# A hybrid attention and retention layer on eight cores: transposes moved off the DMA engines, the norm factor applied behind the products, score products over 64 rows

## Chip, cores and metric

The kernel runs on one Trainium2 chip, the same program on all 8 NeuronCores with other data on each. The time is the device time of the slowest core in microseconds (us). Of one execution there is a profile of every instruction and transfer of that core.

## What is computed

The input x is (4, 8192, 1024) in float32. One layer is: an RMS norm; one projection whose columns are split into attention queries, keys, values and gate, and retention queries, keys, values and gate; sliding-window attention (window 128, 8 query heads on 2 key heads of 64, with a learned sink per head); retention (4 heads, 64 wide keys, 128 wide values, chunks of 128, with rotation, a decay and a state that is carried from chunk to chunk) with a norm per head; both branches times silu of their gates; an output projection; the residual; a last RMS norm.

```python
h = rmsnorm(x, norm_g)
aq, ak, av, az, rq, rk, rv, rz = split(h @ w_in)     # 512 128 128 512 256 256 512 512
a = sliding_window_attention(aq, ak, av, sinks) * silu(az)
r = retention(rq, rk, rv, gn_g) * silu(rz)
out = rmsnorm(x + concat(a, r) @ w_out, final_g)
```

## The kernel before

Each core owns 32 chunks of 128 tokens (half a sequence), the main chunks. It first needs the retention state at their start, and makes it from the 32 chunks before them, the **prefix** (zeros on cores with a first half). The engines' programs are written out by hand, each in one fixed order with semaphore waits; SP (SyncE) issues all transfers, in one queue.

**Prefix**, chunk c. SP loads the rows (`xs`, 7 buffers of 0.5 MB). ScalarE squares them with a row sum (L612), four chunks ahead of its other work; GpSimd raises the sum to -1/2 (L1091); VectorE writes rows times this factor as bf16 (`hh`, L788). TensorE transposes them in eight pieces (L365); VectorE (L797, two chunks of three) or ScalarE (L627) evicts to `hT`; TensorE multiplies with the retention key weights (L346, 8 products of 256 columns); VectorE rotates and decays the keys of two chunks at once (L822 to L826), and TensorE adds keys' times rows (`prefix_state`, L381, 4 products of 512 columns) in PSUM. In between SP brings 16 weight pieces of 0.66 MB through three staging buffers, every second chunk; ScalarE casts them, and VectorE centres the retention value weights. At the end the accumulated sum (`Gbf`) is transposed (L550) and multiplied with the value weights (L558) to the first state `Sst`.

**Main chunks.** In block t the program of TensorE is: scores(t) (L474: keys of one block, 128 rows of which 64 are zeros, `kTa[slot][g]`, with the queries `aqT`, 4 products of 512 columns); project(t+1) (queries, keys and values, retention queries and keys, retention values, and two products for a bound of the norms); retention_scores(t) (L484), state(t) (L518); gates(t+1); values(t) (L495); retention_out(t) (L508, L510); output(t-2) (L540, 16 products of 512 columns). All PSUM banks rotate by `ring_bank`, and each product waits for the operation that empties its bank. ScalarE has the exponentials (L683), squares, copies of queries, values and retention values out of PSUM, the tanh of the gates (L677), and the normalized rows of chunk t+3 (L621). VectorE has the rotation, the keys' copies (L847), gates (L859), denominators, mixtures (L922, L951), residual (L960) and the final scaling (`finish`, L970). GpSimd has the window masks (L1110) and three small powers, one of them `ypow` (L1125) for finish.

Three DMA transposes a block run in SP's queue: `hh` of chunk t+3 to `hT` (L285), the rotated queries and keys `qkp` to `qkT` (L291), and `mix` to `mixT` (L297). After the last block the mixture is transposed by TensorE (L593) and evicted by VectorE (L1060).

## Time and profile before

| | |
|---|---|
| median of three runs | 657.73 us (656.84 to 657.81) |
| the profiled execution | 654.2 us; span of its slowest core 652.7 us |
| spans of the cores | 648.6 to 652.7 us |
| busy: TensorE, VectorE, ScalarE, GpSimd | 586.6, 480.5, 380.4, 195.4 us |
| mean granted TensorE clock | 0.978 of full (core 0) |

The span runs from a core's first to its last instruction; the execution's time has 1.5 us more. Busy time is the union of an engine's instructions. A product's own row (379 ns for 512 columns) is longer than its step in a stream, as products are pipelined.

### The profile page before, as it was taken

Reading aid. Unit: us, or ns where it says so; the run is one execution under the profiler, and the core shown is the slowest. Engines: PE = TensorE matmul, PEld = TensorE weight load, DVE = VectorE, ACT = ScalarE, POOL = GpSimd, SP = SyncE. Lnnn points to the kernel's source line nnn. Section 1 sums busy time; section 2 is a strip of 40 time slices with the busy share of each in tenths; the row PEclk is TensorE's granted clock in tenths of the full one; section 3 lists DMA queues with packets and bytes.
Section 4 is the critical chain, followed back from the end, with each engine's and each line's share of the span. In section 5 each row is a group of like instructions: output and inputs, shape, how many; then the busy total and the mean of one; then the engine's idle time right before and its main releaser. Section 6 shows DMA issues by size and latency. Waiting matters only on the chain.

```text
span 652.7 us, 15618 instructions; the slowest of 8 cores (648.6 to 652.7 us)
## 1 busy us (share of the span) xinstructions
PE 586.6 (90%) x4925; PEld 360.7 (55%) x4999; DVE 480.5 (74%) x990; ACT 380.4 (58%) x664; POOL 195.4 (30%) x253
## 2 busy tenths in 40 slices
PE   0588698797899999999999999999999999999974
PEld 0356466554555556655555666655555655556631
DVE  1679887656677777877777777787777778777774
ACT  2767656468666555665555666666665665654431
POOL 3645342003222222222222333333223222222230
PEclk9989888999899999999999999999999999999996
DMA  8999996455645775555565655466575546754212
GB/s 187 346 307 313 300 297 226 153 171 133 153 104 131 138 138 146 146 134 140 133 131 130 130 131 130 130 131 144 125 142 164 141 131 136 133 114 101 71 50 97
DMA packets 122193, 102.06 MB, mean 156 GB/s; under 512 B 101376, under 2 KB 101760, under 8 KB 122112
## 3 DMA queue, kind: packets, MB, share of 16 engines
q1 hardware_dynamic: 122112, 101.06, 60.7%
q8 instruction: 42, 0.69, 0.4%
q14 instruction: 39, 0.32, 0.2%
HBM read 59.88 MB, written 16.78 MB: 117 GB/s over the span
## 4 chain that ended last, share of the span: by engine, by line
PE 80%; DVE 8%; issue 5%; DMA 4%; ACT 2%; SPq 1%; DVEq 1%; POOL 0%; POOLq 0%; ACTq 0%
PE ps L346 37%; PE ps L540 17%; PE ps L352 10%; PE ps L474 4%; DMA xs<-x_all 3%; PE ps L495 2%; PE ps L381 2%; DVE rotu L822 1%; DVE hT L797 1%; PE ps L484 1%; PE ps L438 1%; DMA qkT<-qkp 1%; PE ps L510 1%; DVE rotw L823 1%; PE ps L518 1%
## 5 line engine op out<-in xcount | busy, mean ns | idle before, releaser
L346 PE MATMUL ps<-Wa,hT 128*128 128x512 bf16 (+2 forms) x1000 | 166.1, 315 | 23.4 <-DVE hT L797 21.7
L346 PEld LDWEIGHTS ps<-Wa,hT 128*128 128x128 bf16 x1032 | 88.6, 99 | 80.1 <-issue 23.6
L683 ACT ACTIVATE PT<-ps,negC 128x1024 bf16<-128x1024 f32 x64 | 70.9, 1108 | 87.2 <-PE ps L474 87.2
L1118 POOL TENSOR_TENSOR gns<-gns,neghalf 128x4 f32<-128x4 f32 x32 | 32.5, 1016 | 291.4 <-DVE gns L946 291.4
L346 PE MATMUL ps<-Wb,hT 128*128 128x512 bf16 x511 | 115.8, 379 | 0.4 <-ACT rv L672 0.4
L540 PE MATMUL ps<-Wo,mixT 128*128 128x512 bf16 x482 | 111.8, 385 | 2.7 <-DVE mixT L1060 1.2
L1110 POOL TENSOR_SCALAR_AFFINE_SELECT PT<-PT 128x1024 bf16<-128x1024 bf16 x63 | 80.8, 1302 | 29.1 <-ACT PT L683 28.7
L540 PEld LDWEIGHTS ps<-Wo,mixT 128*128 128x128 bf16 x512 | 49.3, 99 | 56.2 <-issue 4.8
L346 PEld LDWEIGHTS ps<-Wb,hT 128*128 128x128 bf16 x512 | 48.7, 98 | 53.7 <-issue 0.8
L612 ACT ACTIVATE junk<-xs 128x1025 bf16<-128x1025 f32 x64 | 68.6, 1072 | 15.0 <-DMA xs<-x_all 13.4
L1091 POOL TENSOR_TENSOR stat<-stat,neghalf 128x1 f32<-128x1 f32 x64 | 40.2, 628 | 119.9 <-ACT junk L612 116.5
L677 ACT ACTIVATE gate<-ps 128x512 f32<-128x512 f32 x64 | 38.1, 597 | 63.0 <-PE ps L346 63.0
L822 DVE TENSOR_TENSOR rotu<-ps,tb 128x512 f32<-128x512 f32 x48 | 33.2, 692 | 50.1 <-PE ps L346 48.9
L352 PEld LDWEIGHTS ps<-hT,Wb 128*128 128x128 bf16 x1024 | 61.0, 99 | 7.4 <-issue 0.6
L352 PE MATMUL ps<-hT,Wb 128*128 128x128 bf16 x1024 | 63.6, 221 | 0.0
L970 DVE SCALAR_TENSOR_TENSOR yy<-yy,stat,fg_rep_s 128x1024 f32<-128x1024 f32 (+1 forms) x33 | 41.0, 1245 | 7.6 <-POOL stat L1125 7.6
L847 DVE CAST kTa<-ps 64x128 bf16<-64x128 f32 x66 | 19.1, 289 | 35.8 <-PE ps L346 34.6
L859 DVE SCALAR_TENSOR_TENSOR gate<-gate,ps 128x512 f32<-128x512 f32 x64 | 43.4, 678 | 1.7 <-ACT gate L677 1.7
L960 DVE TENSOR_TENSOR yy<-ps,xs 128x512 f32<-128x512 f32 x64 | 41.0, 681 | 3.0 <-PE ps L540 3.0
L711 ACT ACTIVATE junk<-yy 128x1025 bf16<-128x1025 f32 x32 | 33.8, 1058 | 13.0 <-DVE yy L960 13.0
L474 PE MATMUL ps<-aqT,kTa 128*128 128x512 bf16 x127 | 33.7, 383 | 5.3 <-DVE mix L922 4.8
L672 ACT ACTIVATE rv<-ps 128x512 bf16<-128x512 f32 x32 | 19.1, 597 | 27.3 <-PE ps L346 27.3
(118 smaller groups left out, 913.2 us busy)
## 6 DMA issues: line engine op xcount, KB each, us to landing
xs<-x_all SPq DMA_DIRECT2D x64, 512.0 KB, 8.0
out<-yy SPq DMA_DIRECT2D x31, 512.0 KB, 2.9
wstage<-w_r SPq DMA_DIRECT2D x16, 640.0 KB, 9.2
tb<-tabs SPq DMA_DIRECT2D x32, 256.0 KB, 4.0
wstage<-w_o SPq DMA_DIRECT2D x8, 512.0 KB, 4.4
wstage<-w_k SPq DMA_DIRECT2D x2, 512.0 KB, 7.3
gate<-cs_pre SPq DMA_DIRECT2D x2, 512.0 KB, 11.8
fg_rep_s<-fg_rep SPq DMA_DIRECT2D x1, 512.0 KB, 9.7
```

Of the source, the lines that this page charges most:

```text
L346: last = e.matmul(out, lhsT=hT[c % 2][:, kb * 128:(kb + 1) * 128], rhs=W[:, kb, w0:w0 + n], start=(kb == 0), stop=(kb == 7))
L352: last = e.matmul(out, lhsT=W[:, kb, w0:w0 + 128], rhs=hT[c % 2][:, kb * 128:(kb + 1) * 128], start=(kb == 0), stop=(kb == 7))
L474: last = e.matmul(b, lhsT=kTa[slot][g][:], rhs=aqT[m % 2][:], start=not masked, stop=True)
L540: last = e.matmul(b, lhsT=mixT[m % 2][:, kb * 128:(kb + 1) * 128], rhs=Wo[:, kb, half * 512:(half + 1) * 512], start=(kb == 0), stop=(kb = ...
L612: e.activation(out=junk[:, 0:D + 1], in_=xs[sx][:, 0:D + 1], func=AF.Square, accum_out=stat[st][:, 0:1]).then_inc(s["sqx"], 1)
L683: e.activation(out=PT[m % 2][blk][:], in_=two(pairs(m)[blk]), func=AF.Exp, bias=negC[m % 2][:, 0:1], scale=ATT_SCALE).then_inc(s["exp0"] i ...
L822: e.tensor_tensor(out=u4, in0=src, in1=cC.unsqueeze(2).to_broadcast([128, 8, 2, 32]), op=ALU.mult).then_inc(s["rotu"], 1)
L859: e.scalar_tensor_tensor(out=o, in0=o, scalar=1.0, in1=ring_bank(j, 6 + gi), op0=ALU.add, op1=ALU.mult).then_inc(s["gaz"] if gi == 0 else ...
L960: e.tensor_tensor(out=yy[m % 2][:, half * 512:(half + 1) * 512], in0=ring_bank(m + 3, 8 + half), in1=xs[(NP + m) % NX][:, half * 512:(half ...
L970: e.scalar_tensor_tensor(out=y[:, a:z], in0=y[:, a:z], scalar=stat2[m % 2][:, 2:3], in1=fg_rep[:, a:z], op0=ALU.mult, op1=ALU.mult).then_i ...
L1091: e.tensor_tensor(out=st[:, 2:3], in0=st[:, 0:1], in1=neghalf[:, 0:1], op=ALU.pow).then_inc(s["rstd"], 1)
L1110: e.affine_select(out=p, in_=p, pattern=[[0, 8], [-sgn, 128]], compare_op=op, fill=0.0, base=0, channel_multiplier=sgn).then_inc(s["sel"], 1)
```

## The change

The DMA transposes go. For the main chunks the host passes the rows a second time, transposed (`x_t`, float32); SP loads them (`load_xT`) and GpSimd casts them to `hT` (`transposed_rows`). They are not normalized: the norm factor r is applied behind the products, by a tile `Rb` with the factor along the columns for attention queries and keys (VectorE, `evict_queries`, `evict_keys`; r goes to DRAM and comes back broadcast, `store_r`, `load_r`), as ScalarE's scale for values and tanh, by GpSimd in the rotation table (`scaled_table`), and in two VectorE operations for the gates. `qkp` is half as wide and is transposed by TensorE (`query_key_transposes`), as is `mix` (`mix_transposes`); ScalarE evicts both. Keys lie in one tile of 128 rows and the score products take rows 0 to 63 and 64 to 127 of it and of the queries. The retention output takes the state for two heads in one product. GpSimd decays the state ahead (`decayed_state`), VectorE adds.

In the prefix VectorE copies raw rows to bf16 without waiting for the factor, whose square goes into the key table (`norm_squared`, `key_scale`). From chunk 6 on ScalarE evicts every second chunk and VectorE the others. The rotation and the value weights are split over two chunks. Weight pieces come in another order, two in five chunks, 12 of 16 by the prefix' end; constants come later; x0 comes first. The first state and scores(0) come ahead of the retention queries and the gates of chunk 0, and project(1) behind them. The cast of the output weights moves into blocks 0 to 2. In the tail the last mixture is transposed and multiplied by halves, and the last two output tiles use staging buffers.

```diff
-A_RV, A_AK, A_AV, A_RQ, A_RK = 0, 512, 640, 768, 1024
-B_AQ, B_AZ, B_RZ = 0, 512, 1024
+A_RV, A_AK, A_AV, A_AQ = 0, 512, 640, 768
+B_AZ, B_RZ, B_RQ, B_RK = 0, 512, 1024, 1280
...
     def hte_dve(c):
-        return c % 3 != 2
+        return c < 6 or c % 2 == 0
...
+    def piece_after(c):
+
+        return 2 + (c - 5) // 5 * 2 + (c % 5 == 3) if c >= 5 and c % 5 in (1, 3) else None
...
+        def store_r(c):
+
+            n = c - NP + 1
+            w.wait_ge(s["rstd"], n + 1)
+            e.dma_start(out=r_d[n:n + 1, :].rearrange("o t -> t o"), in_=r_col(c)).then_inc(s[f"rs{n % 2}"], 16)
+
+        def load_r(c):
+
+            n = c - NP + 1
+            w.wait_ge(s[f"rs{n % 2}"], 16 * (n // 2 + 1))
+            if n >= 3:
+                w.wait_ge(s["kT"], (n - 2))
+            e.dma_start(out=Rb[n % 3][:, :], in_=r_d[n:n + 1, :].partition_broadcast(128)).then_inc(s[f"rl{n % 3}"], 16)
...
-        for c in range(2, 5):
+        load_cs(0)
+        for c in range(2, NP + 2):
             load_x(c)
-        load_w(2)
-        nw = 3
-        for c in range(5, NP + NPE):
-            load_x(c)
-            if c % 2 == 0 and nw < 18:
-                load_w(nw)
...
-            if c == 12:
-                e.dma_start(out=gate_all[:, 1024:2048], in_=cs_d[:, 1024:2048]).then_inc(s["cs1"], 16)
-            if c == 28:
...
-        while nw < 20:
-            load_w(nw)
-            nw += 1
+            if piece_after(c) is not None:
...
+            if c == NP - 3:
+                load_xT(NP)
+        store_r(NP - 1)
+        load_r(NP - 1)
+        store_r(NP)
+        load_r(NP)
+        load_w(14)
         load_tb(NP)
+        load_w(15)
+        load_xT(NP + 1)
+        load_w(16)
+        store_r(NP + 1)
+        load_w(17)
+        for i, (t, d) in ((2, (cdtab, cd_d)), (3, (masks, msk_d)), (4, (causal, cz_d))):
+            e.dma_start(out=t[:, :], in_=d[:, :]).then_inc(s[f"late{i}"], 16)
+        load_r(NP + 1)
...
-            e.dma_start_transpose(out=hT[c % 2][:].rearrange("p (k t) -> p k t", k=8), in_=hh(c)[:]).then_inc(s[f"th{c % 2}"], 16)
...
-            e.dma_start_transpose(out=qkT[m % 2][:], in_=qkp[m % 2]).then_inc(s[f"tq{m % 2}"], 16)
...
-            e.dma_start_transpose(out=mixT[m % 2][:].rearrange("p (k t) -> p k t", k=8), in_=mix[m % 2][:]).then_inc(
-                s[f"tm{m % 2}"], 16)
...
             if t + 4 < NM:
                 load_x(NP + t + 4)
             if t + 3 < NM:
+                load_xT(NP + t + 3)
                 load_tb(NP + t + 3)
-            if t + 1 < NM:
-                qk_transposed(t + 1)
+                store_r(NP + t + 3)
             if t >= 3:
                 store(t - 3)
             if t + 3 < NM:
-                rows_transposed(NP + t + 3)
+                load_r(NP + t + 3)
+            if t < 2:
+                for n in range(21 + 3 * t, min(24 + 3 * t, 26)):
+                    load_w(n)
         store(NM - 3)
...
+        def mix_transposes(m, b):
+            w.wait_ge(s["mixr"], m + 1)
+            w.wait_ge(s["rotw"], NP // 2 + min(m + 3, NM))
+            if m == NM - 2:
...
+            for kb in range(8):
+                last = e.transpose(pb[:, kb * 128:(kb + 1) * 128], mix[m % 2][:, kb * 128:(kb + 1) * 128], ident_bf[:])
+            last.then_inc(s["mt"], 1)
+
...
+        def query_key_transposes(j):
+            p = ring_bank(9).bitcast(BF16)
+            w.wait_ge(s["qkb"], NP // 2 + j + 1)
+            w.wait_ge(s["Mk"], j + 2)
+            for i in range(4):
+                last = e.transpose(p[:, i * 128:(i + 1) * 128], qkp[j % 2][:, i * 128:(i + 1) * 128], ident_bf[:])
+            last.then_inc(s["qkt"], 1)
...
                 for g in range(2):
-                    b = bank[first + g]
                     if masked:
-                        e.matmul(b, lhsT=ident_bf[:], rhs=masks[:], start=True, stop=False)
-                    last = e.matmul(b, lhsT=kTa[slot][g][:], rhs=aqT[m % 2][:], start=not masked, stop=True)
+                        e.matmul(bank[first + g], lhsT=ident_bf[:], rhs=masks[:], start=True, stop=False)
+                for g in range(2):
+                    h = slice(g * 64, (g + 1) * 64)
+                    last = e.matmul(bank[first + g], lhsT=kTa[slot][h, :], rhs=aqT[m % 2][h, :], start=not masked, stop=True)
                 last.then_inc(s["sc0"] if blk == 0 else s["sc1"], 1)
...
+            w.wait_ge(s["sbf"], 2 * (m + 1))
             for j in range(2):
+                both = b.rearrange("p (r j e) -> p j r e", r=2, j=2)[:, j]
+                e.matmul(both, lhsT=qT[m % 2][:, j, :], rhs=Sbf[m % 2][:, j, :, :], start=True, stop=False, skip_group_check=True)
                 for r in range(2):
                     q = r * 2 + j
-                    o = b[:, q * 128:(q + 1) * 128]
-                    e.matmul(o, lhsT=scD[m % 2][:, q * 128:(q + 1) * 128], rhs=rv[m % 3][:, q * 128:(q + 1) * 128],
-                             start=True, stop=False)
-                    last = e.matmul(o, lhsT=qkT[m % 2][:, r * 4 + j, :], rhs=Sbf[m % 2][:, j, :], start=False, stop=True)
+                    last = e.matmul(b[:, q * 128:(q + 1) * 128], lhsT=scD[m % 2][:, q * 128:(q + 1) * 128],
+                                    rhs=rv[m % 3][:, q * 128:(q + 1) * 128], start=False, stop=True, skip_group_check=True)
...
             for j in range(2):
-                for r in range(2):
-                    q = r * 2 + j
-                    last = e.matmul(b[:, j * 128:(j + 1) * 128],
-                                    lhsT=qkp[m % 2][:, r * 512 + (2 + j) * 128:r * 512 + (3 + j) * 128],
-                                    rhs=rv[m % 3][:, q * 128:(q + 1) * 128], start=(r == 0), stop=(r == 1))
+                last = e.matmul(b[:, j * 256:(j + 1) * 256], lhsT=qkp[m % 2][:, (2 + j) * 128:(3 + j) * 128],
+                                rhs=rv[m % 3][:].rearrange("p (r j e) -> p j r e", r=2, j=2)[:, j], start=True, stop=True)
...
 
+        out_banks = (ring_bank(10), ring_bank(11))
         project(0)
         for c in range(NP - 3, NP):
             prefix_state(c)
+        first_state_transposes()
+        first_state()
+        scores(0)
+        queries_keys(0)
         gates(0)
-        first_state_transposes()
-        for t in range(NM):
-            if t == 0:
-                project(1)
-                first_state()
-                scores(0)
-            else:
+        query_key_transposes(0)
+        for t in range(NM - 1):
+            if t > 0:
                 scores(t)
-                if t + 1 < NM:
-                    project(t + 1)
+            project(t + 1)
             retention_scores(t)
-            if t < NM - 1:
-                state(t)
-                gates(t + 1)
-            else:
-                output(NM - 3)
+            state(t)
+            if t >= 1:
+                mix_transposes(t - 1, ring_bank(6))
+            gates(t + 1)
             values(t)
             retention_out(t)
-            if 2 <= t < NM - 1:
-                output(t - 2)
-        output(NM - 2)
+            query_key_transposes(t + 1)
+            if t >= 2:
+                output(t - 2, out_banks)
         m = NM - 1
-        w.wait_ge(s["mixr"], NM)
-        pb = bank[3].bitcast(BF16)
-        for kb in range(8):
-            last = e.transpose(pb[:, kb * 128:(kb + 1) * 128], mix[m % 2][:, kb * 128:(kb + 1) * 128], ident_bf[:])
-        last.then_inc(s["mt"], 1)
-        output(NM - 1)
+        scores(m)
+        retention_scores(m)
+        mix_transposes(m - 1, ring_bank(6))
+        output(m - 2, (ring_bank(0), ring_bank(1)))
+        values(m)
...
+        def evict_queries_keys(j):
+            w.wait_ge(s["qkt"], j + 1)
+            if j >= 2:
+                w.wait_ge(s["orr"], j - 1)
+            p = ring_bank(9).bitcast(BF16).rearrange("p (a t) -> p a t", t=128)
+            if j == 0:
+                w.wait_ge(s["setup"], 1)
+            e.activation(out=qT[j % 2][:], in_=p[:, 0:2, :], func=AF.Copy).then_inc(s["qkTe"], 1)
+            for r in range(2):
+                h = slice(r * 64, (r + 1) * 64)
+                e.activation(out=kTp[j % 2][h, r, :, :], in_=p[h, 2:4, :], func=AF.Copy).then_inc(s["qkTe"], 1)
...
+            w.wait_ge(s[f"xl{c % NX}"], 16 * (c // NX + 1))
             if c >= NHS:
                 w.wait_ge(s["g"], c - NHS + 1)
-            e.tensor_scalar(out=hh(c)[:], in0=xs[c % NX][:, 0:D], scalar1=stat[c % 4][:, 2:3], scalar2=None,
-                            op0=ALU.mult).then_inc(s["hh_d"], 1)
+            e.tensor_copy(out=hh(c)[:], in_=xs[c % NX][:, 0:D]).then_inc(s["hh_d"], 1)
...
+        def key_scale(p):
+
...
+        def evict_queries(j):
+            w.wait_ge(s["aq"], j + 1)
+            w.wait_ge(s[f"rl{(j + 1) % 3}"], 16 * ((j + 1) // 3 + 1))
+            if j >= 2:
+                w.wait_ge(s["sc1"], j - 1)
+            e.tensor_tensor(out=aqT[j % 2][:].rearrange("p (j t) -> p j t", j=4),
+                            in0=ring_bank(0).rearrange("p (j t) -> p j t", j=4),
+                            in1=Rb[(j + 1) % 3][:].unsqueeze(1).to_broadcast([128, 4, 128]), op=ALU.mult).then_inc(s["aqT"], 1)
 
         def evict_keys(c, b):
-            for g in range(2):
-                e.tensor_copy(out=kTa[c % NKV][g][g * 64:(g + 1) * 64, :], in_=b[g * 64:(g + 1) * 64, 0:128]).then_inc(s["kT"], 1)
-
+            n = c - NP + 1
+            w.wait_ge(s[f"rl{n % 3}"], 16 * (n // 3 + 1))
+            if n >= 1:
+                w.wait_ge(s["akav"], n)
+            if n >= NKV:
+                w.wait_ge(s["sc1"], n - NKV + 1)
+            e.tensor_tensor(out=kTa[c % NKV][:], in0=b[:, 0:128], in1=Rb[n % 3][:], op=ALU.mult).then_inc(s["kT"], 1)
...
-                                   in1=b[:, j * 128:(j + 1) * 128], op0=ALU.mult, op1=ALU.add).then_inc(s["sst"], 1)
+            w.wait_ge(s["sbf"], 2 * (m + 1))
+            w.wait_ge(s["sdec"], m + 1)
+            e.tensor_tensor(out=Sst[h, :, :], in0=Sdec[h, :, :], in1=kv[h, :, r, :], op=ALU.add).then_inc(s["sst"], 1)
...
+        def decayed_state(m):
+            if m == 0:
+                w.wait_ge(s["late2"], 16)
+                w.wait_ge(s["s0"], 2)
+            else:
+                w.wait_ge(s["sst"], 2 * m)
+            e.tensor_tensor(out=Sdec[:], in0=Sst[:], in1=cdtab[:].rearrange("p (j x) -> p j x", j=2), op=ALU.mult).then_inc(s["sdec"], 1)
+
+        def scaled_table(j):
+
+            c = NP + j
+            w.wait_ge(s[f"tl{tbx(c)}"], 16 * (j // NTB + 1))
+            w.wait_ge(s["rstd"], j + 2)
+            e.tensor_scalar(out=tb[tbx(c)], in0=tb[tbx(c)], scalar1=r_col(c), scalar2=None, op0=ALU.mult).then_inc(s["tbr"], 1)
+
+        def transposed_rows(c):
+            m = c - NP
+            w.wait_ge(s[f"xt{m % 2}"], 16 * (m // 2 + 1))
+            if m < 2:
+                w.wait_ge(s["kp"], NP - 1 + m)
+                if m == 1:
+                    w.wait_ge(s["akav_p"], 1)
+            else:
+                w.wait_ge(s["rz"], m - 1)
+            e.tensor_copy(out=hT[c % 2][:], in_=xT[m % 2]).then_inc(s["hTc"], 1)
```

## Rows read from the trace of the kernel before

**Rows 1.** Busy time by stages: us, engines' busy us (instructions), PEclk, DMA share, GB/s.
```profile
15.00:117.90 102.90, 76.41 (x615) 54.95 (x626) 82.39 (x140) 68.74 (x111) 44.80 (x66) 0.93 0.90 287
117.90:187.50 69.60, 61.36 (x529) 38.08 (x537) 41.95 (x98) 42.59 (x70) 10.42 (x11) 0.98 0.57 152
187.50:623.10 435.60, 432.65 (x3698) 260.49 (x3752) 338.16 (x729) 259.45 (x470) 129.05 (x138) 1.00 0.57 131
623.10:652.60 29.50, 16.16 (x88) 7.16 (x86) 15.94 (x24) 7.28 (x12) 6.75 (x8) 0.81 0.23 81
```
**Rows 2.** The chain of waits in one steady block: start us, us, what.
```profile
234.18 0.86 PE ps L474 x4
...
241.90 3.45 PE ps L346 x16
...
246.34 3.40 PE ps L540 x15
249.74 0.86 PE ps L474 x4
```
**Rows 3.** Transfers from 20 to 105 us.
```profile
DMA packets 7330, 26.62 MB, mean 313 GB/s; under 512 B 1072, under 2 KB 1328, under 8 KB 7320
...
q1 hardware_dynamic: 7320, 26.51, 97.3%
```
**Rows 4.** Timeline of TensorE, first and last (32nd) keys of the prefix: start us, us, what.
```profile
22.80 1.86 PE L346 MATMUL ps<-Wa,hT 128*128 128x256 bf16 x8 [2.06 <-DVE hT L797]
...
117.87 1.03 PE L346 MATMUL ps<-Wa,hT 128*128 128x256 bf16 x8 [2.46 <-DVE hT L797]
```
**Rows 5.** Timeline of ScalarE, squares of row tiles x31 and x32.
```profile
102.53 1.06 ACT L612 ACTIVATE junk<-xs 128x1025 bf16<-128x1025 f32 x1 [1.14 <-DMA xs<-x_all]
...
104.31 1.06 ACT L612 ACTIVATE junk<-xs 128x1025 bf16<-128x1025 f32 x1 [0.62 <-DMA xs<-x_all]
```
**Rows 6.** Waits of TensorE from 117.9 to 187.5 us: total us, times, longest.
```profile
PE ps L474 <- DVE mix L922: 4.8, 2, 2.5
PE ps L346 <- DVE hT L797: 2.5, 1, 2.5
```
**Rows 7.** Groups of the whole span by form: busy us, mean ns | idle before.
```profile
L1110 POOL TENSOR_SCALAR_AFFINE_SELECT PT<-PT 128x1024 bf16<-128x1024 bf16 x63 | 80.8, 1302 | 29.1 <-ACT PT L683 28.7 <-issue 0.3
...
L621 ACT ACTIVATE hh<-xs,stat 128x1024 bf16<-128x1024 f32 x30 | 34.2, 1139 | 1.3 <-POOL stat L1091 1.3
...
L474 PE MATMUL ps<-aqT,kTa 128*128 128x512 bf16 x127 | 33.7, 383 | 5.3 <-DVE mix L922 4.8 <-DVE Sst L1023 0.3
...
L1103 POOL TENSOR_TENSOR tb<-gate,dkt 128x256 f32<-128x256 f32 x32 | 21.7, 697 | 0.0
...
L847 DVE CAST kTa<-ps 64x128 bf16<-64x128 f32 x66 | 19.1, 289 | 35.8 <-PE ps L346 34.6
L661 ACT ACTIVATE aqT<-ps 128x512 bf16<-128x512 f32 x32 | 18.9, 590 | 2.8 <-PE ps L352 2.6
...
L474 PEld LDWEIGHTS ps<-aqT,kTa 128*128 128x128 bf16 x128 | 12.2, 98 | 20.6 <-issue 6.8
...
L627 ACT ACTIVATE hT<-ps 128x1024 bf16<-128x1024 bf16 x11 | 11.2, 1020 | 20.6 <-PE ps L365 20.6
```
**Rows 8.** The chain of waits in the transition, sixteen transposes of the first state.
```profile
135.37 0.89 PE ps L550 x16
```
**Rows 9.** Timeline of VectorE behind the value products of a steady block.
```profile
246.01 0.17 DVE L902 TENSOR_TENSOR den<-ps,esk 128x8 f32<-128x8 f32 x1 [0.40 <-PE ps L495]
...
248.79 0.68 DVE L859 SCALAR_TENSOR_TENSOR gate<-gate,ps 128x512 f32<-128x512 f32 x1
```
**Rows 10.** Timeline of the tail.
```profile
637.82 0.75 PE L593 MATMUL ps<-ident_bf_s,mix 128*128 128x128 bf16 x8 [3.46 <-DVE mix L951]
...
639.72 6.19 PE L540 MATMUL ps<-Wo,mixT 128*128 128x512 bf16 x16 [1.15 <-DVE mixT L1060]
...
648.86 1.41 DVE L970 SCALAR_TENSOR_TENSOR yy<-yy,stat,fg_rep_s 128x512 f32<-128x512 f32 x2 [2.15 <-POOL stat L1125]
```

638 lines of the change are left out of this document (380 added, 258 removed).

## The prediction

> **What bounds the kernel now.** I read the table by stages first [rows 1]; the reader is to see four stretches with four limits. From 187.5 to 623.1 us, 28 like blocks, TensorE is busy for 432.65 of 435.6 us; VectorE (338.2), ScalarE (259.5) and GpSimd (129.1) have room. There only TensorE's own work counts: one block takes from one score product to the next, 249.74 - 234.18 = 15.56 us [rows 2]. In the prefix (15 to 117.9 us) TensorE does 76.4 us of work in 102.9, while the transfers hold the DMA engines for 97% of the time at 313 GB/s [rows 3]: bytes are the limit. The transition to the steady blocks has 69.6 - 61.4 = 8.2 us without TensorE work, and the tail is 29.5 us long with 16.2 us of it.
>
> **The prefix, bytes.** Ahead of the last prefix row tile x31 the queue now carries 14 of the 16 mixed weight pieces (0.655 MB each) and all late constants. After the change it carries 10 pieces; cdtab, masks, causal and fg_rep (together 1.05 MB) come later, and one transposed row tile (0.52 MB) comes earlier. That is 2.62 + 1.05 - 0.52 = 3.15 MB less; at 313 GB/s x31 lands 10.1 us sooner. ScalarE waits for x31 until 102.53 [rows 5], so it lands at 92.4.
>
> **The prefix, what follows the last tile.** The keys of chunk 31 start at 117.87 [rows 4], 15.4 us behind x31. ScalarE squares rows four chunks ahead and evicts in the same order, so its wait for rows holds up evictions; that stays. What goes is the reciprocal root of GpSimd ahead of the rows, and the long VectorE stretch of a rotation and a weight piece in one. Worked out: x32 lands one piece and one tile (1.18 MB, 3.8 us) after x31, at 96.2; its square ends at 97.4, chunk 29 is evicted by 98.4; the chunks then go by TensorE's own pace, 0.86 (state, 4 of 512 columns at 3.45 / 16 = 0.216, [rows 2]) + 0.45 (transposes, 8 at 0.0556, [rows 8]) + 0.88 (keys, 8 of 256 columns, about half of 0.216 each) = 2.2 us each; the transposes of 31 end at 101.6, its eviction by ScalarE (1.02 us, [rows 7]) at 102.8, and its keys start at 103. Gain: 15. VectorE hides behind this: for two chunks it has two raw copies (1.4), one eviction instead of four in three chunks (0.6), the rotation (2.1), half a weight piece (0.9) and two small new operations (0.4), 5.4 us or 2.7 per chunk; 31 of them from 14 us on end at 98. This cover is thin. If the engines keep today's step, (117.87 - 22.80) / 31 = 3.07 us a chunk [rows 4], the keys come at 14 + 95 = 109 and the gain is 9. The other end is 20, when the lag is all pace.
>
> **The transition.** Added: three times four query and key transposes and two times eight of the mixture, 28 x 0.0556 = 1.6 us. New waits: the first state is now copied, transposed and multiplied with nothing of project(1) or gates(0) beneath it (about 1.4 us of copies exposed), and project(1) waits for grz behind gates(0) (tanh and gate, 1.4 us). Gone: the 2.5 us behind the last hT eviction, and 0.9 us for the squared queries. Two waits for the mixture, 4.8 us, stay, as blocks 0 and 1 still have no output product over them [rows 6]. Net +1. The norm factor's way through DRAM (store_r, then load_r) makes SP wait twice around the end of the prefix, and behind it stand four weight pieces, the last one also behind ScalarE's cast of piece 14. I follow them: the last piece is cast at about 119.5 and needed at 119.3. So this is covered, barely; each us that it is late is a us.
>
> **A steady block, TensorE.** Added: 12 transposes. Sixteen of them ran back to back in 0.89 us [rows 8], 0.0556 each, the pace of any 128-column product: +0.67. The state and output products of the retention keep their columns and lose four instructions, at some 2.3 ns each: -0.01. The score products (4 of 512 columns) now take 0.86 us [rows 2]. Each uses half the rows of the array, neighbours use different halves and write different banks. No row of before has such a product. Lower bound: each pair runs at once, 0.43. Upper bound: no overlap, 0.86. Going from full products to half ones and back may have to empty the array twice: nothing at best; at worst the whole of what a product takes beyond its pace, 379 - 216 = 163 ns, and a weight load of 98 ns [rows 7], 0.26 each, 0.52 for both. I take the pairs as overlapping and the switches at the middle, 0.26: the scores then cost 0.69, a saving of 0.17. Block: +0.67 - 0.17 - 0.01 = +0.49, times 28: +13.6 us.
>
> The Trainium skill, TensorEngine Tiling (Array Packing), Key Properties, has it that different tiles load and multiply in parallel, and that changing the tiling mode drains the engine. By its first half alone the block would grow by 0.24, with its second half by what the drain costs; no run here shows either so far.
>
> **A steady block, the other engines.** VectorE gains the query eviction (0.61 by its 512-column neighbours) and loses one of two key evictions (0.29, [rows 7]); state adds are of 64 rows and 256 columns: 12.1 becomes about 12.6 of 16.05. Its path that comes closest: from the last value product to the second gate 249.47 - 246.01 = 3.5 us [rows 9], then project may start; TensorE needs 0.44 + 0.22 + 3.45 + 0.69 = 4.8 for what lies between. Slack 1.3. ScalarE loses the rows (1.14) and the query copy (0.59), gains the mixture eviction (1.02, all [rows 7]) and four small copies (0.3 to 0.4 each): 9.3 becomes 10.3. GpSimd has 4.6 now and gains the cast of the transposed rows, the table times the factor, and the decayed state. The cast has no row: 1.3 like the select over as many elements, 2.8 at the rate of its two-input products (0.70 for 256, [rows 7]); table 0.7 to 1.4; state 0.7. Sum 7.3 to 9.5 of 16.05. Behind the cast stands ypow, and VectorE's finish waits for that, with about 0.9 us to spare before denominator; at the slow end the block loses up to 0.5. On SP three transposes go and a transposed-row load, store_r and load_r come. store_r waits for rstd; behind it are a store, load_r and the next row loads, needed two blocks later: 30 us of cover. The transfers are at 131 GB/s in this stretch [rows 1] against 313 in the prefix, so 34 GB/s more is hidden, and the transposes' disappearance gives nothing, as TensorE waits for none.
>
> **The tail.** Now the last mixture is transposed at 637.82 after 3.5 us of idle TensorE, the last output product runs 6.19 us instead of 3.45 at the lower clock (1.2 instead of 2.4 GHz), and the end comes 3.8 us after finish starts at 648.86 [rows 10]. After: the attention half is transposed and multiplied while the retention half is still being normed, so idle stretches shrink to about 1 us each. From the first score product: output(29) ends at 6.4, output(30) at 10.8, first half product 11.9 to 13.6, second 14.5 to 16.2, then VectorE (two finishes stand ahead of the residual) 18.1, square and power 20.1, end 24.0. Against 29.5: -5.5; if the clock falls all the same, -2.5.
>
> **Sum.** -15 + 1 + 13.6 - 5.5 = -5.9. The profiled execution took 654.2 us (span 652.7), so 648.3; it lies 3.5 below the median of 657.73, so a median of 651.8.
>
> **Rivals.** (a) Clean pairs: the switches cost nothing. Block +0.23, times 28 = 6.4: 644.6. For it: the columns; against: a change of shape between dependent streams. (b) The other side: the half-height products do not overlap, yet the switches drain (0.26 in all): block +0.67 + 0.26 - 0.01 = 0.92, 25.7 us, -15 + 1 + 25.7 - 5.5 = +6.2: 663.9. It decides from a block growth of 19.5 / 28 = 0.70 on. (c) Prefix step stays at 3.07 because VectorE and TensorE hand over as now: gain 9 not 15: 657.8. For it: VectorE is busy 82.4 of 102.9 us there [rows 1]. (d) The half-height products do nothing, neither overlap nor drain: block +0.66, 18.4: 656.6. (e) Transposes run at their full length, not at the pace of products: a 128-column product takes 219 ns alone, so 12 x (0.219 - 0.056) x 28 = +55: 707. The rows show 0.0556 in a stream [rows 8], so next to nothing for it.
>
> TensorE: Matmul & The Clock Gate, Part 4, of the Trainium skill gives about 275 ns for such a transpose in one kernel; the trace's sixteen in 0.89 us disagree.
>
> **Chances.** Forecast 0.42, (a) 0.22, (b) 0.14, (c) 0.12, (d) 0.09, (e) 0.01. About 0.2% (1.3 us) is what a measurement can tell from no change. Faster: forecast, (a), half of (d), a little of (c): 0.70. Same: most of (c), half of (d): 0.12. Slower: (b), (e), the bad edge of (c): 0.18. The range goes from (a) with a somewhat larger prefix gain to just short of (b): 642 to 662; the forecast's own is 647 to 657.
>
> **What would show it.** Prefix keys of chunk 31 near 103 and x31 ahead of 93; the first steady block (with an output product) ending near 174; a block period of 16.05; L474's successors starting in pairs within a few ns, with a gap before the first and after the last; TensorE busy 99% from there on; the last output products at 216 ns each. Wrong would be: a period above 16.3, TensorE waiting for hTc, qkTe or aqT in the steady blocks, weight pieces later than 120, or a granted clock below full in the blocks.

## The result, and the profile after

The changed kernel takes 971.51 us (median; 967.42 to 975.12), the kernel before 657.29 in the same job: a ratio of 1.4786, with a 95% interval of 1.4709 to 1.4862. Slower by nearly half, where 651.8 was forecast. Chance of a slower kernel on record: 0.18, and its worst case was 707.

The page of the changed kernel: busy time, granted clock and DMA share in 40 slices, the transfer queue, and the chain that ended last.
```profile
span 965.9 us, 16716 instructions; the slowest of 8 cores (946.1 to 965.9 us)
PE 659.3 (68%) x5160; PEld 394.9 (41%) x5233; DVE 504.3 (52%) x1015; ACT 428.2 (44%) x756; POOL 279.2 (29%) x314
PEclk9999767987698998978998879998896998889799
DMA  8998176413678678536676547655754766566612
q1 hardware_dynamic: 38304, 95.63, 60.1%
DMA 64%; issue 16%; SPq 11%; PE 5%; DVE 2%; ACT 1%; POOL 0%; DVEq 0%; POOLq 0%; ACTq 0%
DMA r_row<-rst 56%; DMA xs<-x_all 6%; SPq L291 3%; DMA tb<-tabs 2%; SPq L257 2%; PE ps L638 2%; SPq L302 1%; PE ps L406 1%; SPq L316 1%; SPq L267 1%; SPq L308 1%; SPq L270 1%; ACT junk L718 1%; PE ps L441 0%; SPq L365 0%
```
The line to read is the last: 56% of the chain is one transfer, `r_row<-rst`, the store of the norm factor, 512 bytes in all. TensorE, which was to be busy 99% of the time from the first steady block on, is busy for 68% of the span. The transfer queue is in use for 60% of the span though it moves 100 GB/s on the mean.

Executions in which all four cores of a die were held at a lower clock for most of the time are left out of the comparisons here and below, save for two kernels with 4-byte stores, whose cores differ in clock in every execution.

The stages, cut at 93 us, 200 and 300 (columns as in [rows 1]):
```profile
15.00:93.00 78.00, 64.17 (x538) 46.77 (x548) 71.18 (x151) 53.93 (x83) 27.07 (x31) 1.00 0.99 320
93.00:200.00 107.00, 51.17 (x415) 31.56 (x419) 33.99 (x74) 36.30 (x59) 17.88 (x20) 0.78 0.51 97
200.00:300.00 100.00, 64.51 (x505) 38.04 (x509) 45.12 (x93) 44.27 (x77) 26.61 (x30) 0.82 0.43 74
300.00:620.00 320.00, 232.85 (x1793) 136.01 (x1816) 167.38 (x335) 139.84 (x258) 100.20 (x103) 0.89 0.68 78
```
The prefix is fine: TensorE busy 64.2 of 78 us, transfers at 320 GB/s. The first store is issued at 93.3, and from there the engines fall idle. The timeline of SP's queue shows one turn of its loop:
```profile
399.43 0.40 SPq L291 DMA_DIRECT2D tb<-tabs  x1
399.92 1.27 SPq L308 DMA_DIRECT2D r_row<-rst  x1
401.28 1.09 SPq L365 DMA_DIRECT2D out<-yy  x1
423.28 0.32 SPq L316 DMA_DIRECT2D Rb<-r_row  x1
423.69 0.79 SPq L257 DMA_DIRECT2D xs<-x_all  x1
...
450.57 1.04 SPq L308 DMA_DIRECT2D r_row<-rst  x1
```
`load_r` stands at 423.28, 23.4 us behind the store that it waits for, and behind `load_r` stand the next row tile, transposed rows and table. The 33 stores come from 93.3 to 890.8 us, 24.9 us apart: that is the block now, instead of 15.56 [rows 2]. The stages of 10 us in the same stretch show that SP's wait is not all:
```profile
400.00:410.00 10.00, 8.31 (x44) 3.81 (x44) 5.11 (x11) 4.82 (x10) 0.00 (x0) 0.86 1.20 162
410.00:420.00 10.00, 2.10 (x24) 1.15 (x22) 0.00 (x0) 1.35 (x2) 0.00 (x0) 0.82 0.22 23
420.00:430.00 10.00, 4.07 (x17) 2.24 (x19) 6.10 (x14) 2.34 (x6) 3.65 (x4) 0.50 0.12 41
430.00:440.00 10.00, 9.95 (x94) 6.24 (x94) 6.20 (x12) 6.16 (x11) 7.16 (x7) 0.99 1.35 155
440.00:450.00 10.00, 8.08 (x59) 4.06 (x57) 4.35 (x13) 3.45 (x6) 0.60 (x2) 1.00 0.07 3
```
The DMA share goes over 1 (records that overlap), then nearly nothing moves for 20 us, output tile and rows included. TensorE waits 13.61 us for `scD` until 425.71. Over the whole span VectorE waits 78.0 us for `Rb` ahead of `aqT`, and ScalarE 72.5 us for `aqT`.

### The profile page after: what moved, and what is told of

Read it like the earlier page. It is cut to its first block, busy times and chain, and to the rows that moved or that the text cites. A ratio compares the mean times of both kernels' runs of the same rounds, so it can differ in the third digit from the quotient of the medians.

```text
span 965.9 us, 16716 instructions; the slowest of 8 cores (946.1 to 965.9 us)
## 1 busy us (share of the span) xinstructions
PE 659.3 (68%) x5160; PEld 394.9 (41%) x5233; DVE 504.3 (52%) x1015; ACT 428.2 (44%) x756; POOL 279.2 (29%) x314
## 4 chain that ended last, share of the span: by engine, by line
DMA 64%; issue 16%; SPq 11%; PE 5%; DVE 2%; ACT 1%; POOL 0%; DVEq 0%; POOLq 0%; ACTq 0%
DMA r_row<-rst 56%; DMA xs<-x_all 6%; SPq L291 3%; DMA tb<-tabs 2%; SPq L257 2%; PE ps L638 2%; SPq L302 1%; PE ps L406 1%; SPq L316 1%; SPq L267 1%; SPq L308 1%; SPq L270 1%; ACT junk L718 1%; PE ps L441 0%; SPq L365 0%
## 5 line engine op out<-in xcount | busy, mean ns | idle before, releaser
L406 PE MATMUL ps<-Wb,hT 128*128 128x512 bf16 (+1 forms) x993 | 216.4, 368 | 32.6 <-ACT rv L778 13.8
L406 PEld LDWEIGHTS ps<-Wb,hT 128*128 128x128 bf16 x1024 | 99.6, 102 | 123.8 <-issue 50.8
L1158 DVE SCALAR_TENSOR_TENSOR yy<-yy,stat,fg_rep_s 128x1024 f32<-128x1024 f32 x30 | 38.5, 1283 | 154.5 <-POOL stat L1352 154.5
L412 PE MATMUL ps<-hT,Wa 128*128 128x128 bf16 x1288 | 89.4, 234 | 27.5 <-issue 24.4
L412 PEld LDWEIGHTS ps<-hT,Wa 128*128 128x128 bf16 x1288 | 82.5, 106 | 39.7 <-issue 39.4
L406 PE MATMUL ps<-Wa,hT 128*128 128x128 bf16 (+1 forms) x519 | 85.4, 311 | 14.1 <-ACT sqq L760 14.1
L801 ACT ACTIVATE gate<-ps,rst 128x512 f32<-128x512 f32 x64 | 43.7, 686 | 70.3 <-PE ps L406 63.8
L1307 POOL TENSOR_SCALAR tb<-tb,rst 128x512 f32<-128x512 f32 x32 | 51.3, 1602 | 69.4 <-DMA tb<-tabs 69.3
L1024 DVE TENSOR_TENSOR aqT<-ps,Rb 128x512 bf16<-128x512 f32 x32 | 22.1, 691 | 88.7 <-DMA Rb<-r_row 78.0
L406 PEld LDWEIGHTS ps<-Wa,hT 128*128 128x128 bf16 x520 | 44.1, 104 | 46.0 <-issue 17.3
L760 ACT ACTIVATE sqq<-aqT 128x512 bf16<-128x512 bf16 x32 | 20.1, 629 | 72.6 <-DVE aqT L1024 72.5
## 6 DMA issues: line engine op xcount, KB each, us to landing
xs<-x_all SPq DMA_DIRECT2D x64, 512.0 KB, 10.3
```

The costliest lines, as they stand in the source:

```text
L406: last = e.matmul(out, lhsT=hT[c % 2][:, kb * 128:(kb + 1) * 128], rhs=W[:, kb, w0:w0 + n], start=(kb == 0), stop=(kb == 7))
L412: last = e.matmul(out, lhsT=W[:, kb, w0:w0 + 128], rhs=hT[c % 2][:, kb * 128:(kb + 1) * 128], start=(kb == 0), stop=(kb == 7))
L801: e.activation(out=gate[j % 2][:, gi * 512:(gi + 1) * 512], in_=ring_bank(7 + gi), func=AF.Tanh, scale=r_col(NP + j)).then_inc(s["tanh"], 1)
L1158: e.scalar_tensor_tensor(out=y[:, a:z], in0=y[:, a:z], scalar=stat2[m % 2][:, 2:3], in1=fg_rep[:, a:z], op0=ALU.mult, op1=ALU.mult).then_i ...
L1307: e.tensor_scalar(out=tb[tbx(c)], in0=tb[tbx(c)], scalar1=r_col(c), scalar2=None, op0=ALU.mult).then_inc(s["tbr"], 1)
```

## The experiments

Theory 1: the store of 128 pieces of 4 bytes is dear in itself and holds up the other transfers. Theory 2: the round trip on SP's in-order queue costs, whatever the pieces. Theory 3: another part of the change does.

**The store left out.**
```diff
-            e.dma_start(out=r_d[n:n + 1, :].rearrange("o t -> t o"), in_=r_col(c)).then_inc(s[f"rs{n % 2}"], 16)
+            pass
...
-            w.wait_ge(s[f"rs{n % 2}"], 16 * (n // 2 + 1))
-            e.dma_start(out=Rb[n % 3][:, :], in_=r_d[n:n + 1, :].partition_broadcast(128)).then_inc(...)
+            e.dma_start(out=Rb[n % 3][:, :], in_=cd_d[0:1, 0:128].partition_broadcast(128)).then_inc(...)
```


> The changed kernel without the store of the norm factor: load_r reads a constant row of 512 bytes instead and waits for nothing, so the attention's queries and keys are not scaled by their true factor; all other work and every other transfer stay. Theory 1 (the store of 128 pieces of 4 bytes is what is dear, by its own time and by what it holds up on the queues): the blocks fall from about 24 us to about 16, and the kernel to 635 to 660 us. Theory 2 (the round trip, store then wait then load, on SP's one queue is what is dear, whatever the pieces): the same 635 to 660. Theory 3 (another part of the change, the transposed-row loads, GpSimd's longer work or the 64-row scores, sets the 24 us): stays above 900 us.

Measured: 679.73 us (677.34 to 680.48, six executions). Theory 3 falls: 292 of the 314 us hang on the store. But 680 is above the expected 660 and above the kernel before (655.87 there). The spans of the cores in the profiled execution say why: six of eight took 647.8 to 649.5 us at a mean clock of 0.984 to 0.990, two took 673.8 and 675.8 at 0.948 and 0.940. That is a second cause, taken up below. On an undisturbed core the block is what the prediction had:
```profile
175.39 0.54 PE ps L573 x4
...
411.91 3.45 PE ps L637 x16
415.36 0.54 PE ps L573 x4
415.90 2.34 PE ps L411 x40
```
(415.36 - 175.39) / 15 = 16.00 us a block.

**The store kept, nobody waiting for it.**
```diff
         def store_r(c):
+            if n >= 4:
+                w.wait_ge(s[f"rs{n % 2}"], 16 * (n // 2 - 1))
...
         def load_r(c):
-            w.wait_ge(s[f"rs{n % 2}"], 16 * (n // 2 + 1))
-            e.dma_start(out=Rb[n % 3][:, :], in_=r_d[n:n + 1, :].partition_broadcast(128)).then_inc(...)
+            e.dma_start(out=Rb[n % 3][:, :], in_=cd_d[0:1, 0:128].partition_broadcast(128)).then_inc(...)
```


> As the kernel without the store, but the 4-byte pieces are still written, and SP waits for a write only four writes later, so there is no round trip; load_r reads the constant row (the true factor is left out). Theory 1 (the write of 128 pieces of 4 bytes itself holds up the other transfers): still far above the kernel before, 850 to 970 us. Theory 2 (only the round trip costs): 635 to 660 us, as without the store.

Measured: 816.36 us (794.92 to 844.78, three executions). Without any round trip the pieces still cost 816.4 - 679.7 = 137 us by the medians. The three executions lie 50 us apart and their cores had mean clocks from 0.88 to 0.96, so this is a rough figure, 115 to 165. All three are below the 850 at which Theory 1 had its lower edge, so it is right in kind and too high. The rest, 971.5 - 816.4 = 155 us (127 to 177), is what the wait for their landing adds.

**The round trip kept, one piece of 512 bytes.**
```diff
-            e.dma_start(out=r_d[n:n + 1, :].rearrange("o t -> t o"), in_=r_col(c)).then_inc(s[f"rs{n % 2}"], 16)
...
+            e.dma_start(out=r_d[n:n + 1, :], in_=crow[0:1, :]).then_inc(s[f"rs{n % 2}"], 16)
```


> The round trip with all its waits stays, but the store writes one piece of 512 bytes from one partition instead of 128 pieces of 4 bytes (it writes a constant, so the true factor is left out). Theory 1 (the small pieces cost): store to load falls from about 23 us to 2 to 5 us and the kernel to 635 to 665 us. Theory 2 (the round trip on SP's queue costs): still above 850 us, load_r waiting 15 us or more behind each store.

Measured: 678.66 us (678.63 to 681.25), the time without a store, with two or four cores at the lower clock in each execution. SP's queue, on core 2:
```profile
405.19 0.24 SPq L310 DMA_DIRECT2D r_row<-crow  x1
406.08 0.34 SPq L367 DMA_DIRECT2D out<-yy  x1
406.57 0.32 SPq L318 DMA_DIRECT2D Rb<-r_row  x1
```
From store to load it is 1.38 us instead of 23.4, with the same waits. Theory 2 falls: the round trip costs nothing that shows when the store is quick.

**The pieces added to the kernel before.** Four kernels write one column of 128 partitions in each of 32 blocks, waited for only at the end; they differ in how far apart the pieces lie and how long they are.
```diff
+    r_d = dram("r_row", [NM, CH], F32, kind="Internal")
...
+            e.dma_start(out=r_d[t:t + 1, :].rearrange("o t -> t o"), in_=dkt[:, t:t + 1]).then_inc(s["sc4"], 16)
```


> The kernel before, with one addition: in each of the 32 blocks SP writes one column of 128 partitions as 128 pieces of 4 bytes to memory, and nothing waits for it until the end. Theory 1 (the pieces hold up all other transfers): some 5 to 10 us more in each block, 800 to 950 us. Theory 2 (only the round trip costs): 657, no change beyond 0.5%.

> The kernel before with 128 pieces of 4 bytes written per block as in the earlier experiment, but each piece 512 bytes from the next in memory. If the pieces cost because they fall into the same short stretch of memory (512 bytes in all), the time falls back to 655 to 670. If it is their number or their being shorter than some unit, it stays at 740 or more, as with pieces side by side.

> The kernel before with 128 pieces of 512 bytes written per block (65 KB each time), as many pieces as in the earlier experiment, 128 times the bytes. If the number of pieces costs, 740 or more again; if their length of 4 bytes costs, 655 to 665, the bytes alone being 4 GB/s more.

> The kernel before with 128 pieces of 4 bytes written per block, 64 bytes apart (side by side gave 740 to 848 us, 512 bytes apart 657.6). If the stretch of memory that pieces get in each other's way in is 64 bytes or less: 657. If it is 512 bytes: eight pieces share one, and some 85% of the loss remains, above 720.

> The kernel before with 128 pieces of 4 bytes written per block, 32 bytes apart. At 64 bytes apart they cost nothing (657.9), side by side 83 us or more. If two pieces in one stretch of 64 bytes are enough to hold each other up: 680 to 750. If the stretch is 32 bytes or the pieces must touch: 657.

| pieces, 128 per block | us | the kernel before, same job |
|---|---|---|
| 4 bytes, side by side | 740.05 and 847.94 | 655.87 |
| 4 bytes, 32 bytes apart | 655.11 | 656.20 |
| 4 bytes, 64 bytes apart | 657.91 | 656.84 |
| 4 bytes, 512 bytes apart | 657.60 | 656.45 |
| 512 bytes, side by side (65 KB) | 657.13 | 656.45 |

The first row has two executions, the others one each; the difference that they are read for is 84 us or more. Neither the number of pieces nor their length costs: only 4-byte pieces next to each other do, 84 us in the faster execution. At 32 bytes apart, where my expectation left 680 to 750 open, nothing is left. The transfer queue of the first and of the 512-byte spacing, the same 126,720 packets and 101.07 MB:
```profile
q1 hardware_dynamic: 126720, 101.07, 103.5%
```
```profile
q1 hardware_dynamic: 126720, 101.07, 60.8%
```
and the stretch from 145 to 300 us of the one, then of the other:
```profile
145.00:300.00 155.00, 108.07 (x811) 61.91 (x824) 72.72 (x161) 66.21 (x113) 27.47 (x30) 0.83 1.04 92
```
```profile
145.00:300.00 155.00, 147.39 (x1236) 89.40 (x1254) 113.62 (x247) 96.40 (x168) 42.70 (x46) 0.98 0.61 138
```
The same packets take 1.9 times as long (1.035 x 738.5 us against 0.608 x 656.1), and TensorE loses 147.4 - 108.1 = 39 us of 155. That pieces which touch, or share a stretch of at most 32 bytes of memory, are written one behind the other fits these rows. Distances between 4 and 32 bytes were not run, and the mechanism inside is argued, not shown.

The Trainium skill, DMA: Bandwidth & Descriptors, Specifications, has it that transfers below 512 bytes make the DMA read, modify and write. If that alone were the price here, pieces 32, 64 or 512 bytes apart would have paid it too, and they did not.

**The factor's row made on the chip.** GpSimd multiplies the identity by the factor column, TensorE multiplies ones by that, VectorE copies the product to `Rb`.
```diff
-            e.dma_start(out=r_d[n:n + 1, :].rearrange("o t -> t o"), in_=r_col(c)).then_inc(s[f"rs{n % 2}"], 16)
...
-            e.dma_start(out=Rb[n % 3][:, :], in_=r_d[n:n + 1, :].partition_broadcast(128)).then_inc(s[f"rl{n % 3}"], 16)
...
+        def factor_diagonal(c):
...
+            e.tensor_scalar(out=dg[n % 3][:], in0=ident_bf[:], scalar1=r_col(c), scalar2=None, op0=ALU.mult).then_inc(s["dg"], 1)
...
+                e.matmul(ring_bank(5)[:, 128:256], lhsT=ones_bf[:], rhs=dg[(j + 2) % 3][:], start=True, stop=True)
...
+        def factor_rows(n, b):
+            e.tensor_copy(out=Rb[n % 3][:], in_=b).then_inc(s["rb"], 1)
```


> The changed kernel in full, but the norm factor's row is made on the chip: GpSimd multiplies the identity by the factor column, TensorE multiplies ones by it (128 columns a block), VectorE copies the product; no store and no load through memory. Theory 1 (the 4-byte pieces were all of the loss): each block 16.0 + 0.06 = 16.1 us, undisturbed cores at 650 to 655 us of span as in the run without a store (649), and the kernel between 652 and 682, the upper end if two or more cores again show a granted clock of 0.81 after the transition, which cost 27 us there. Rival: the way over GpSimd and VectorE is late for the query and key evictions, TensorE waits for them, and the block is 17 us or more: above 685.

> As the kernel with the factor made on the chip, with one part undone: the score products take all 128 rows again, the keys in two tiles filled up with zeros, which costs VectorE two small evictions more a block. If pairs of 64-row products overlap (four in 0.54 us in the run without a store, against 0.86 for full ones), the block grows by 0.3 us, 31 blocks by 10 us. If the 64-row form gains nothing, no difference within 1 us.

Measured: 682.41 us (681.9 to 683.93) for the first, and undisturbed cores at 648.9 to 655.0 us of span in the profiled execution. So the factor's row on the chip is nearly free. With full score products (zeros in the other half, two more evictions) 686.57, undisturbed cores at 656.4 to 660.5. The chain of its blocks on core 2:
```profile
323.45 0.86 PE ps L555 x4
324.32 2.23 PE ps L388 x40
...
339.73 0.86 PE ps L555 x4
```
Full: 0.86, and a block of 16.28 us. By halves: 0.54, and a block of 16.05 us in the last kernel below, whose factor also comes from the chip (core 3, nothing else different in its blocks):
```profile
304.29 0.54 PE ps L555 x4
320.34 0.54 PE ps L555 x4
```
The pairs save 0.32; the 40 products behind them take 2.34 (at 415.90 above) instead of 2.23, so going back to full products costs 0.11. The pairs themselves take 0.11 more than two steps of 0.216, which would be the price of going over to them. Net 0.2 us a block; I expected 0.3.

By the Trainium skill, TensorEngine Tiling (Array Packing), Key Properties, different tiles work at once and a change of tiling mode drains the engine; the trace agrees with the first half, 0.86 to 0.54, and the 0.11 us behind the pairs fits the second.

**The clock of two cores.** In each of the 25 executions of the five kernels of this kind (no store, one-piece store, factor on the chip, full scores, and the next one), two to eight cores, always both of a neighbouring pair, lost clock. The five profiled executions show how, a grant of 0.81 for a while; in the other 20 it is read from mean clocks of 0.93 to 0.95 and spans mostly 17 to 29 us above those of the other cores. Core 2, disturbed, then core 0, undisturbed, of one execution of the kernel with the factor on the chip:
```profile
130.00:165.00 35.00, 29.58 (x254) 19.05 (x252) 22.59 (x50) 26.39 (x45) 13.51 (x15) 0.90 0.56 165
165.00:327.00 162.00, 162.00 (x1208) 91.95 (x1206) 110.76 (x231) 93.42 (x168) 67.94 (x78) 0.81 0.27 97
```
```profile
130.00:165.00 35.00, 29.38 (x250) 19.40 (x250) 21.84 (x48) 26.45 (x46) 12.62 (x15) 0.90 0.45 160
165.00:327.00 162.00, 160.95 (x1418) 96.84 (x1437) 136.22 (x271) 112.32 (x205) 92.11 (x94) 1.00 0.34 118
```
Up to 165 us they are alike. Then one has 162 us at 0.81, 1208 products against 1418, and ends 26 us later. In the profiled executions it starts within a few us of that place: the second steady block, just behind these idle stretches of TensorE (timeline of core 2):
```profile
139.93 0.39 PE L555 MATMUL ps<-aqT,kTa 64*128 64x512 bf16 x2 [2.24 <-DVE mix L1095]
156.77 0.39 PE L555 MATMUL ps<-aqT,kTa 64*128 64x512 bf16 x2 [2.24 <-DVE mix L1095]
```
The clock in short slices says more. In the profiled execution without a store all eight cores have a mean of 0.72 to 0.77 from 156 to 162 us. In slices of 1 us that is a fall to 0.50 for some 3 us behind the second idle stretch (core 3 at 158 to 161, core 4 at 155 to 158), and then 1.00 again. Cores 4 and 5 go on to 0.81 at about 165, the others do not. In the profile of the kernel before, whose idle stretches there are 2.5 and 2.3 us long, five cores have 0.72 to 0.73 in one of the slices from 150 to 162, not all in the same one; all come back to 1.00 and stay there.

Of the kernel before none of the 33 executions that are compared here shows the stretch. But five more, with a whole die at a lower clock, are not among them, and in one of these (752.63 us) a pair on the other die has 673.2 and 675.6 us at 0.94, which looks like it; there is no profile of it. Three more kernels ask what sets it off: six more row tiles in the prefix queue; a pause of TensorE ahead of the first gates; and ten products of 512 columns in each of the two idle stretches above.
```diff
+            if c in (6, 10, 14, 18, 22, 26):
+                e.dma_start(out=pad[:, :], in_=x_d[c * CH:(c + 1) * CH, :]).then_inc(s["pad"], 16)
```


> The kernel with the factor made on the chip, with six more row tiles (0.52 MB each, 3.15 MB, read into a tile that nobody uses) spread over the prefix queue: the prefix becomes as long as it was before the change, about 10 us longer, everything else stays. In the runs so far without the 4-byte store two or four cores of each execution had a granted clock of 0.81 for 162 us from the second steady block on, and none of the kernel before. Theory 4 (what was done in the prefix, its higher busy share, is what the clock answers to): no 0.81 stretch on any core, 660 to 666 us, faster than the 682 in spite of more work. Theory 5 (the transition or the first blocks decide): the stretch stays, 690 to 694 us.


```diff
         queries_keys(0)
+        w.wait_ge(s["pause"], 1)
         gates(0)
```


> The kernel with the factor made on the chip, with TensorE made to wait once, some 6 to 12 us ahead of the first gates (GpSimd does 20 idle casts of 1.04 us there), the prefix as it is. Theory 4 (the activity up to then, taken over a longer time): the pause lowers it and the 0.81 stretch of 162 us goes or becomes rarer, 659 to 667 us. Theory 5 (a step from idle to full work sets it off): the stretch stays or comes on more cores, 688 to 695 us.


```diff
+            if t in (1, 2):
+                w.wait_ge(s["gaz"], t + 1)
+                for k in range(10):
+                    e.matmul(bank[7], lhsT=ident_bf[:], rhs=masks[:], start=True, stop=True)
             if t > 0:
                 scores(t)
```


> The kernel with the factor made on the chip, with the two idle stretches of TensorE of 2.2 us ahead of the scores of blocks 1 and 2 filled with ten products of 512 columns whose result nobody reads. Theory 5 (the step from idle to full work sets off the 0.81 stretch): it goes, 650 to 656 us. Theory 4 (the activity): it stays, 680 to 684 us.

| kernel | executions with the 0.81 stretch | us |
|---|---|---|
| factor on the chip | 6 of 6 | 682.41 |
| ... and prefix as long as before | 6 of 6 | 691.44 |
| ... and TensorE pauses once | 3 of 4 | 695.54 in these, 670.15 in the fourth |
| ... and two idle stretches filled | 3 of 8 | 678.38 in these, 653.19 in the other five |
| ... and four filled (below) | 0 of 6 | 652.16 |

Theory 4 falls with the longer prefix: less dense, it changes nothing but its own 9 us. The pause leaves it open whether the stretch became rarer, as 3 of 4 is too few to tell. Filling idle stretches is what helps, though more work is done: with two filled, no core of the profiled execution, one of the five without the stretch, falls below 1.00 from 150 to 168 us.

**Four idle stretches filled, and the transposes alone.**
```diff
+        def fill(n):
+            for k in range(n):
+                e.matmul(bank[7], lhsT=ident_bf[:], rhs=Wb[:, 0, 0:512], start=True, stop=True)
...
+        w.wait_ge(s["rv"], 1)
+        fill(7)
         first_state_transposes()
...
+            if t <= 2:
+                w.wait_ge(s["gaz"], t + 1)
+                fill(10 if t > 0 else 6)
```


> The kernel with the factor made on the chip, with four idle stretches of TensorE around the start of the steady blocks filled with 512-column products that nobody reads (7 ahead of the first state, 6 ahead of project(1), 10 each ahead of the scores of blocks 1 and 2). With two filled, 3 of 8 executions still had the 0.81 stretch on some cores, against 6 of 6 with none filled. Theory 5 (idle stretches followed by full work set it off): rarer still, at most 1 execution in 6; 652 to 655 us without it. Theory 6 (something else decides, and the filling only helps by chance): 3 or more in 8 again, 678 to 682 us in those.

> The kernel before, with 12 transposes of 128 columns added on TensorE in each of 29 steady blocks, ahead of the output product and into its bank; nobody reads them. At the pace of the stream (0.056 us each) they add 0.67 us a block, 19 to 20 us in all: 675 to 677; at 0.22 to 0.28 us each 77 us or more: above 730. If the transposes on TensorE are what makes the 0.81 stretch of 162 us possible (Theory 7), some cores show it, and 700 to 705; the kernel before alone, whose TensorE has the same idle stretches, has not shown it in 20 executions.

The filled kernel takes 652.16 us (650.41 to 655.81), the kernel before 656.2 in the same job: ratio 0.9943, 95% interval 0.992 to 0.9966, so 0.6% faster than the kernel before, a little but clear of noise. No core shows the stretch in six executions, and none of the profiled one falls below 1.00 from 150 to 168 us. Two limits: 0 of 6 does not differ surely from 3 of 8, and this kernel ran on another chip than the ones without filling, which showed the stretch on each of their three chips.

The kernel before with 12 transposes a block took 675.07 and 676.50 us where its cores were undisturbed: +19 to +20, or 0.056 us for each of 12 x 29. Two further executions, 711 and 720, had the four cores of one die at 0.89 to 0.94. Six of these cores took over 30 us more than the others, but one pair (694.9 and 699.6 us at 0.94) took 24 to 28 us more, about what the stretch costs. There is no profile of either, so Theory 7 stays open.

## Why the prediction was wrong

**The step that failed** is the sentence on `store_r` and `load_r`: "store_r waits for rstd; behind it are a store, load_r and the next row loads, needed two blocks later: 30 us of cover", and "34 GB/s more is hidden". I priced the store by its bytes, 512, and asked only what its waits hold up. It was a term of zero and measured 292 us by the medians: some 137 for what side-by-side 4-byte pieces do to all transfers of the core, some 155 for SP's wait of 21 to 23 us in front of the loads of rows. Against a core that loses no clock (649.4 us of span, the changed kernel 965.9) it is 317. The cover of 30 us was counted for the loads behind one wait; a wait in each block, longer than a block (15.56 us), eats any cover, as SP's loop then has a period of its own, 24.9 us. No row of before had such a store, and I set no upper bound for it, as I had for the score products and the cast, which rows of before did not show either.

**The second miss** is the clock, which the last sentence of the prediction names only as something that would make it wrong. It cost some 26 us on the slowest core in 28 of the 29 executions without the 4-byte store and without filled idle stretches. The transition was costed with two waits for the mixture staying (4.8 us, [rows 6]), priced by their length. They were there (4.5 us); that they set off the loss of clock fits the filled kernels but is not shown.

**The other steps**, on undisturbed core 3 of the kernel without the store, cut at its own stage borders:
```profile
15.00:101.44 86.44, 72.63 (x603) 51.40 (x601) 77.06 (x162) 58.74 (x89) 31.14 (x36) 0.98 0.90 292
101.44:175.39 73.95, 64.26 (x550) 40.85 (x550) 42.86 (x96) 52.07 (x85) 24.11 (x24) 0.95 0.66 205
175.39:623.30 447.91, 447.91 (x3978) 267.66 (x3980) 374.56 (x730) 302.70 (x556) 216.43 (x222) 1.00 0.33 113
623.30:649.30 26.00, 13.63 (x95) 6.78 (x94) 16.68 (x24) 9.01 (x14) 7.18 (x8) 0.94 0.21 82
```
| term | forecast | measured against [rows 1] |
|---|---|---|
| prefix (keys of 31 from 117.87) | -15 (at 103) | -16.4 (at 101.44) |
| transition, 69.6 us | +1 | 73.95 - 69.63 = +4.3 |
| 28 blocks, 15.56 each | +13.6 (16.05) | 447.91 - 435.6 = +12.3 (16.00) |
| tail, 29.5 us | -5.5 | 26.0 - 29.5 = -3.5 |
| sum | -5.9 | -3.3 |

Span 649.4 against 652.7. In the changed kernel itself the keys of chunk 31 start at 100.69:
```profile
98.51 0.61 PE L425 MATMUL ps<-ident_bf_s,mixT 128*128 128x128 bf16 x8
98.95 1.04 PE L406 MATMUL ps<-Wb,hT 128*128 128x256 bf16 x8
100.04 0.81 PE L441 MATMUL ps<-hh,PT 128*128 128x512 bf16 x3
100.69 1.04 PE L406 MATMUL ps<-Wb,hT 128*128 128x256 bf16 x8
```
The prefix step held: 117.87 - 100.69 = 17.2 us of gain there, 15 forecast. Row tile x31 was squared at 91.39, where 92.4 was forecast for its landing. All rivals fall by the rows: pairs overlap (0.54 for 0.86), against (b) and (d); the two switches cost 0.11 + 0.11 = 0.22 us, near the 0.26 of the forecast and not nothing, against (a); the keys of chunk 31 are not at 109, against (c); transposes go at 0.056 us, against (e). The scores thus cost 0.65 where 0.69 was forecast. The transition is mis-sized by 3.3 us: the waits that the step named are there (first state 1.5 and 0.5, first gate 1.5), but TensorE's clock is 0.95 against 0.98 [rows 1], 0.05 x 73.95 - 0.02 x 69.63 = 2.3 us by my estimate; 1 us is left over. The tail's gain is 2 us smaller: TensorE waits 1.51 us for the mixture at 626.97, so output(29) ends 7.8 us behind the first score product where the step had 6.4. Its clock (0.94 against 0.81 [rows 1]) did rise as the step supposed.

GpSimd's cast took 1.04 us, below my bounds of 1.3 to 2.8, and its table 1.60, above 0.7 to 1.4. VectorE was busy for 374.56 / 28 = 13.4 us a block and ScalarE for 10.8, more than the 12.6 and 10.3 of the step. TensorE waits for none of them in the blocks (busy for 447.91 of 447.91 us).

## What to carry to other kernels

Price a transfer by how its pieces lie in memory, not by its bytes: a column of 128 partitions written side by side, 4 bytes each, took 21 to 23 us and stalled the core's other transfers, and the same column 32 bytes apart, or a row from one partition, cost nothing that shows. For turning a column into a row that all partitions have, a diagonal and a product with ones cost 0.06 us of TensorE a block here. A wait that comes once in each block and is longer than the block is not covered by any number of buffers: ask for its period, not only for its cover. When a change removes the known waits and the sum still doesn't come out, look at the granted clock core by core before looking for another wait; and treat short idle stretches of TensorE ahead of its densest work as something that may cost more than their length (here by the filled kernels, the cause not shown).

## What the runs showed of the hardware that I had not expected

- Completion of a store of 128 adjacent 4-byte pieces takes 21 to 23 us in the blocks (9.5 for the first one), against 1.4 for one piece of 512 bytes.
- Pairs of neighbouring cores can be granted 0.81 for some 160 us while the others stand at 1.00. The five profiles of kernels with two idle stretches of 2.2 us ahead of dense blocks show it, and the spans and mean clocks of their 20 other executions agree with it; of 6 executions with four stretches filled none shows it. The Trainium skill, TensorE: Matmul & The Clock Gate, Part 1, tells of a current limiter that takes a whole die to 13/16 (0.8125) and holds it there while the load lasts; the level agrees with the 0.81 here, but that it can be one pair, and that it ends after some 160 us with TensorE as busy as before (273.0 of the next 273 us on core 2), does not.
- What stays open: the kernel before has idle stretches of 2.5 and 2.3 us at the same place and shows the 0.81 stretch in none of the 33 executions. Why the denser kernel does was not found. In the kernel without a store all eight cores have their short fall to 0.50 within the same 7 us, in the kernel before at more scattered times; whether that matters was not tried. Filled stretches go with its absence, the cause is not shown.
